# Router input turned by VectorE from the stored rows, and the router's product moved in front of the output projection

## The diff under test

- The router weights are loaded so that partition p holds channels 8p to 8p+7, the order in which `xs` holds the rows; a small tile `gainp` holds the gain in the same order.
- For tiles 0 to 6 `rows_norm` and the two bank reads of `rows_evac` are gone. `rows_turned` writes `hB` from `xs` with 16 VectorE transposes of 32 x 256 (squares of 32 x 32) behind `rows_store`.
- Tile 7 keeps the matmul against the diagonal matrix, with the raw rows read at a stride of 8 elements. The diagonal matrix is formed for tile 7 alone.
- `rows_logits(t-1)` now stands behind the last query block and the wait for the attention output's copies, in front of the output projection of tile t. The attention output's matmuls wait for the logits of the tile before the one they waited for.

```diff
@@ loads, SyncE
-            sp.dma_start(wrt[:, :, 0:NG], I["w_router_group"][0].rearrange("(k p) g -> p k g", p=P)).then_inc(sem("router_loaded"), 16)
+            sp.dma_start(wrt[:, :, 0:NG], I["w_router_group"][0].rearrange("(p k) g -> p k g", p=P)).then_inc(sem("router_loaded"), 16)
...
+            sp.dma_start(gainp, I["param_rows"][ROWS["norm_moe_w"][0]:ROWS["norm_moe_w"][0] + KT, :].rearrange("r c -> (r c)").rearrange("(p k) -> p k", k=KT)).then_inc(sem("router_loaded"), 16)
@@ TensorE
             def rows_norm(i):
-                pe.wait_ge(sem("xs_ready"), 18 + i + 1)
+                pe.wait_ge(sem("xs_ready"), 19)
                 pe.wait_ge(sem("o_ready"), i * 2 + 4)
+                pe.wait_ge(sem("lg_ready"), i)
...
-                        m = pe.matmul(banks[6 + q][:, k * P:(k + 1) * P], Xr[:, i, (4 * q + k) * P:(4 * q + k + 1) * P], rowdiag[i % 2],
+                        m = pe.matmul(banks[6 + q][:, k * P:(k + 1) * P], Xr[:, i, 4 * q + k:D:KT], rowdiag[i % 2],
...
                 m.then_inc(sem("pT_ps"), 1)
-                if t > 0:
-                    rows_norm(t - 1)
                 if not last:
-                    queries(t + 1, range(4, 6))
-                if t > 0:
-                    rows_logits(t - 1)
-                if not last:
-                    queries(t + 1, range(6, 7))
+                    queries(t + 1, range(4, 7))
                 pe.wait_ge(sem("pT_ready"), t * 2 + 2)
                 pe.wait_ge(sem("o_ready"), t * 2 + 2)
-                if t > 0:
-                    pe.wait_ge(sem("lg_ready"), t)
+                if t > 1:
+                    pe.wait_ge(sem("lg_ready"), t - 1)
...
                 if not last:
                     queries(t + 1, range(7, 8))
                 pe.wait_ge(sem("o_ready"), t * 2 + 4)
+                if t > 0:
+                    rows_logits(t - 1)
                 for h in range(2):
@@ VectorE
+            def rows_turned(i):
+                dve.drain()
+                for q in range(4):
+                    for b in range(4):
+                        m = dve.transpose(hB[32 * q:32 * q + 32, :, i * P + 32 * b:i * P + 32 * b + 32], xs[i % 2][32 * b:32 * b + 32, :, 32 * q:32 * q + 32])
+                m.then_inc(sem("hT_ready"), 2)
+
             def rows_evac(i):
-                for q in range(2):
-                    dve.wait_ge(sem("xsT_ps"), 2 * (18 + i) + q + 1)
+                dve.wait_ge(sem("router_loaded"), 144)
+                for q in range(2 if i == TT - 1 else 0):
+                    dve.wait_ge(sem("xsT_ps"), 2 * 18 + q + 1)
...
                     rows_store(t - 1)
+                    rows_turned(t - 1)
                     rows_evac(t - 1)
```

More of the change, by code:

```diff
@@ L306, in program @@
         gainrow = unit(42)
+        gainp = small[:, 48:56]
         ysb = [unit(48 + s)[0:CAP, :] for s in range(2)]
@@ L624, in load_down @@
                 sp.dma_start(WD[s], I["w_exp_down"][0, ds(e, 1)].rearrange("o (k p) n -> p (o k) n", p=P)).then_inc(sem("wd0") if s == 0 else sem("wd1"), 16)
-            sp.dma_start(wrt[:, :, 0:NG], I["w_router_group"][0].rearrange("(k p) g -> p k g", p=P)).then_inc(sem("router_loaded"), 16)
+            sp.dma_start(wrt[:, :, 0:NG], I["w_router_group"][0].rearrange("(p k) g -> p k g", p=P)).then_inc(sem("router_loaded"), 16)
             for g in range(NG):
-                sp.dma_start(wrt[:, :, NG + EPG * g:NG + EPG * g + EPG], I["w_router_expert"][0, g].rearrange("(k p) e -> p k e", p=P)).then_inc(sem("router_loaded"), 16)
+                sp.dma_start(wrt[:, :, NG + EPG * g:NG + EPG * g + EPG], I["w_router_expert"][0, g].rearrange("(p k) e -> p k e", p=P)).then_inc(sem("router_loaded"), 16)
             sp.dma_start(brt[:, 0:NG], I["b_router_group"].to_broadcast((P, NG))).then_inc(sem("router_loaded"), 16)
             sp.dma_start(brt[:, NG:NG + NE], I["b_router_expert"].rearrange("a g e -> a (g e)").to_broadcast((P, NE))).then_inc(sem("router_loaded"), 16)
+            sp.dma_start(gainp, I["param_rows"][ROWS["norm_moe_w"][0]:ROWS["norm_moe_w"][0] + KT, :].rearrange("r c -> (r c)").rearrange("(p k) -> p k", k=KT)).then_inc(sem("router_loaded"), 16)
             sp.dma_start(gainrow, I["param_rows"][ROWS["norm_moe_w"][0]:ROWS["norm_moe_w"][0] + KT, :].rearrange("(o k) d -> o (k d)", o=1).to_broadcast((P, D))).then_inc(sem("router_loaded"), 16)
@@ L1069, in rows_logits @@
             def rows_logits(i):
-                pe.wait_ge(sem("router_loaded"), 128)
+                pe.wait_ge(sem("router_loaded"), 144)
                 pe.wait_ge(sem("hT_ready"), 4 + 2 * (18 + i + 1))
@@ L1836, in _ @@
             dve.sem_inc(sem("x_attn"), 4)
-            moe_gain = cols("norm_moe_w").rearrange("p (k o) -> p k o", o=1)
+            moe_gain = gainp.rearrange("p (k o) -> p k o", o=1)
             def rows_diag(i):
                 dve.wait_ge(sem("ss_ready"), 18 + i + 1)
-                if i >= 2:
-                    dve.wait_ge(sem("xsT_ps"), 2 * (18 + i - 1))
                 dve.reciprocal(rstd[:, i:i + 1], rstd[:, i:i + 1])
                 dve.drain()
-                dve.tensor_scalar(rowdiag[i % 2], ident[:, :], rstd[:, i:i + 1], None, ALU.mult).then_inc(sem("xs_ready"), 1)
+                if i == TT - 1:
+                    dve.tensor_scalar(rowdiag[i % 2], ident[:, :], rstd[:, i:i + 1], None, ALU.mult).then_inc(sem("xs_ready"), 1)
             def rows_store(i):
                 dve.wait_ge(sem("xn_stored0") if i % 2 == 0 else sem("xn_stored1"), 16 * (i // 2) + 16)
-                dve.wait_ge(sem("router_loaded"), 128)
+                dve.wait_ge(sem("router_loaded"), 144)
                 natural = lambda v: v.rearrange("p (c k) -> p c k", k=KT)
```

## What the kernel has to compute

```python
    h = rmsnorm(x, norm_xattn_w[l])
    mem_n = rmsnorm(mem, norm_mem_w[l])
    x = x + memory_cross_attention(h, mem_n, w_q[l], w_k[l], w_v[l], w_o[l])
    h = rmsnorm(x, norm_moe_w[l])
    x = x + hierarchical_moe(h, w_router_group[l], b_router_group[l], ...)
...
def hierarchical_moe(h, w_rg, b_rg, w_re, b_re, w_gate, w_up, w_down):
    hf = h.reshape(-1, D_MODEL)
    logits1 = (hf @ w_rg).astype(jnp.float32) + b_rg
    ...
    logits2 = jnp.einsum('nd,gde->nge', hf, w_re).astype(jnp.float32) + b_re
```

## Baseline

| | before |
|---|---|
| median of three (lowest to highest) | 1857.6 us (1855.16 to 1859.64) |
| the profiled execution: its time, its span | 1856.94 us, 1855.3 us |
| busy share of the span: PE, DVE, ACT, POOL | 92%, 43%, 18%, 9% |
| chain that ended last: PE, DVE | 87%, 7% |
| one tile of attention in mid-stage (two score starts, 1009.62 to 1049.57 us) | 39.95 us |
| last tile of attention, from its scores to the start of the output projection | 24.8 us |

### Its profile

One profiled execution on the slowest core, in us unless ns is written; L12 is line 12 of the kernel. 1 busy time (PEld: TensorE's weight loads), 2 busy tenths in 40 slices (PEclk: granted clock), 3 DMA queues, 4 the chain that ended last, 5 costly groups with the idle time before them and its releaser, 6 DMA issues.

```text
span 1855.3 us, 42972 instructions
## 1 busy us (share of the span) xinstructions
PE 1707.5 (92%) x18830; PEld 1214.1 (65%) x18830; DVE 803.5 (43%) x1588; ACT 326.9 (18%) x591; POOL 173.7 (9%) x223
## 2 busy tenths in 40 slices
PE   7999999999998689999999998499999999999970
PEld 5454444998898244568778885387777777777740
DVE  3946766567664821110233333443333233333216
ACT  3124334121222220111222222000000000000002
POOL 3000000132221400000000000040000000000003
PEclk9999999899998899999999998699999999999995
DMA  5433110231132231523000002589999999999937
GB/s 202 153 120 130 34 37 15 67 76 40 48 76 93 91 136 34 193 90 107 12 12 13 23 12 103 210 278 389 387 396 402 395 404 396 395 402 394 392 133 271
DMA packets 92137, 332.17 MB, mean 179 GB/s; under 512 B 15766, under 2 KB 38412, under 8 KB 83180
## 3 DMA queue, kind: packets, MB, share of 16 engines
q1 hardware_dynamic: 78732, 279.03, 40.6%
q0 software_dynamic: 9600, 38.57, 6.2%
q10 hardware_dynamic: 3696, 12.98, 1.8%
HBM read 284.65 MB, written 40.66 MB: 175 GB/s over the span
## 4 chain that ended last, share of the span: by engine, by line
PE 87%; DVE 7%; issue 2%; DMA 1%; ACT 1%; DVEq 1%; SPq 0%; ACTq 0%; POOLq 0%
PE bank L1146 19%; PE bank L720 13%; PE bank L1167 13%; PE bank L1040 6%; PE bank L1120 6%; PE bank L1000 6%; PE bank L938 2%; PE bank L1112 2%; PE bank L949 2%; DVE arena L1513 2%; PE bank L1084 2%; PE bank L1026 1%; PE bank L946 1%; PE bank L1018 1%; DVE arena L2057 1%
## 5 line engine op out<-in xcount | busy, mean ns | idle before, releaser
L1146 PEld LDWEIGHTS bank<-arena 128*64 128x64 f32 x8448 | 353.4, 138 | 49.2 <-issue 32.2
L1146 PE MATMUL bank<-arena 128*64 128x96 f32 x8448 | 359.6, 248 | 23.9 <-DVE arena L2000 23.9
L720 PE MATMUL bank<-arena 128*128 128x512 f32 x576 | 249.8, 594 | 2.6 <-DVE arena L1508 1.8
L1167 PE MATMUL bank<-arena 128*96 128x512 f32 x528 | 234.5, 597 | 1.5 <-DVE arena L2023 1.5
L720 PEld LDWEIGHTS bank<-arena 128*128 128x128 f32 x576 | 108.9, 190 | 140.0 <-issue 140.0
L2000 DVE STREAM_TRANSPOSE arena<-arena 32x256 f32<-32x256 f32 x396 | 172.0, 434 | 19.7 <-DMA arena<-d_xn,itab 13.7
L1167 PEld LDWEIGHTS bank<-arena 128*96 128x96 f32 x528 | 83.5, 163 | 128.3 <-issue 122.8
L1040 PE MATMUL bank<-arena 128*128 128x128 f32 x1024 | 119.5, 276 | 1.1 <-DVE arena L1834 1.1
L1040 PEld LDWEIGHTS bank<-arena 128*128 128x128 f32 x1024 | 117.1, 192 | 2.2 <-issue 1.9
L2028 DVE COPY arena<-bank 96x512 f32<-96x512 f32 x33 | 22.7, 687 | 211.1 <-PE bank L1167 210.8
L1120 PE MATMUL bank<-arena 128*128 128x512 f32 x256 | 111.3, 593 | 1.2 <-ACT arena L1408 1.2
(11 more groups left out here) (329 smaller groups left out, 1998.4 us busy)
## 6 DMA issues: line engine op xcount, KB each, us to landing
arena<-in_w_exp_gate SPq DMA_DIRECT2D x33, 2048.0 KB, 22.3
arena<-in_w_exp_up SPq DMA_DIRECT2D x33, 2048.0 KB, 23.0
arena<-in_w_exp_down SPq DMA_DIRECT2D x33, 2048.0 KB, 22.6
d_y<-arena ACTq DMA_DIRECT2D x33, 384.0 KB, 8.9
arena<-in_w_in_tiles SPq DMA_DIRECT2D x18, 512.0 KB, 3.7
d_y<-arena POOLq DMA_DIRECT2D x1, 8064.0 KB, 37.2
arena<-in_x SPq DMA_DIRECT2D x4, 1024.0 KB, 8.5
arena<-in_w_mix_out SPq DMA_DIRECT2D x2, 2048.0 KB, 8.2
```

Of the source, the lines that this page charges most:

```text
L720: m = pe.matmul(banks[2 * s + h][:, :], wring[s][:, k, :], hT[:, k, 512 * h:512 * h + 512], start=(k == 0), stop=(k == KT - 1))
L1146: m = pe.matmul(bank[h:h + 64, f * CAP:(f + 1) * CAP], w[:, k, f * P + h:f * P + h + 64], xbT[s][:, k, :], start=(k == 0), stop=(k == KT - 1))
L1167: m = pe.matmul(banks[5 + h][0:CAP, :], hidT[:, k, :], WD[s][:, k, 512 * h:512 * h + 512], start=(k == 0), stop=(k == 3))
```

## Measured

New time over old: 0.9947, so faster.

The changed kernel took 1847.6 us, the median of 9 runs (1842.74 to 1851.1); the kernel before took 1856.91 us over 9 runs (1852.03 to 1860.05). The medians differ by 9.3 us. The ratio, taken over all the runs, is 0.9947, with a 95% interval of 0.9934 to 0.9960: 9.8 us less, between 7.4 and 12.3.

A forecast was written before the change was run, and what follows sets the result against it. TensorE alone was taken to bound the attention stage, 39.95 us a tile; 10.7 us from removed matmuls in tiles 1 to 6 plus 2.5 in tile 7 made 13.2 us less, 1844.4 us, between 1841 and 1851.

The forecast's parts named there:

- VectorE's new work hides behind TensorE's: Attention stage, tile 4: 16 VectorE transposes, 7.1 us, end near 1027.6, before the logits near 1031.9 us, some 4 us spare.
- strongest way to the other side: Attention stage: transposes take 0.95 us each at wider pitch, TensorE waits 3.8 us a tile, time about 1874 us; slower 0.04.
- Tile 7: Last attention tile, no queries to fill gaps: output projection starts near 1151.4 in place of 1154.23, about 2.5 us earlier.
- Behind it the chain to the experts stays: From tile 7's output projection to the expert stage: the chain of waits stays as it was.
- nothing given back: Expert stage: TensorE waits for no weights there, so the stage should give back none of the gain.

## Review

### Why the prediction was right, and where it was off

**The main cause.** TensorE sets the time in the attention stage, and the change takes 8 matmuls (16 instructions) off it in each of tiles 1 to 6, those that made the router's input by multiplying with a diagonal matrix. The tile went from 39.95 us to 38.16, by 1.79, which is just what these matmuls took; from tile 0 to tile 7 that makes 275.40 - 264.68 = 10.7 us. With the logits moved alone and the matmuls kept, the tile stayed at 39.95 us and the kernel took 0.9981 of the time before (0.997 to 0.9992). With the matmuls removed and the logits left in their old place the kernel took 1897.6 us, ratio 1.0226, as TensorE then stood waiting for VectorE 3.1 us a tile and ran at a low clock after that. So the removal brings the gain and the move lets the kernel keep it.

**VectorE's new work hides behind TensorE's: right.** I reckoned 16 transposes at 0.44 us, 7.1 us, with some 4 us to spare. They took 7.18 us at a median of 436 ns each, and 4.0 us were left in tile 4. The strongest way to the other side, transposes twice as slow for the wider pitch of their writes, did not come: 432 to 442 ns for all 112 of them.

**Tile 7: right in direction, too small.** I forecast that the output projection of the last tile would start 2.5 us earlier, and the trace shows 4.0 (24.76 us from the first score, then 20.74). The terms of that forecast give 1154.23 - 1151.4 = 2.8 us, not 2.5. The rest of the miss lies in two terms taken as the kernel before ran them, partly at a low granted clock (0.50 and 0.84 in two windows): the attention output at 6.2 us and the logits with the ranks at 3.0. They took 5.46 and 1.98 + 0.44, the logits in a stretch where the granted clock was 1.00. By the run that moves the logits alone, 2.8 of the 4.0 us are the move's. The transposes still ended before TensorE came to the logits, but only just, at 1139.75 us against 1140.09; ScalarE's copy of the attention output was what TensorE waited for.

**"Behind it the chain to the experts stays": this step failed.** The forecast gave the work behind tile 7's output projection no change, and had no term for the stride. Tile 7 still makes its normed rows by the matmul, and the new channel order makes it read the raw rows at a stride of 8 elements. That took 4.22 us in place of 2.05. The 2.05 us had been hidden beside VectorE's 2.01 us of rows for the store; the 4.22 us outlast them, and the logits start 2.0 us later for it. The logits then ran at a granted clock of 0.50, 3.60 us in place of 2.25, and from the start of the output projection to the end of the ranks the stretch grew by 3.1 us. In the kernel before with this order alone, all eight tiles strided, the tile in mid-stage grew by 2.0 us, the kernel took 1870.69 us (ratio 1.0081), and the last stretch grew by 3.3 us. I had read the stride in the diff as a mere change of names. In the changed kernel the clock fell to 0.50 while the strided matmuls ran (near 1161 us), in the kernel before only within the logits (near 1175.7 us, 4.6 us after the first of these matmuls, against 1.7). Why it fell sooner was not tested.

**The sum.** From the first score to the end of the last ranks: 10.7 + 4.0 - 3.1 = 11.6 us less (323.29 to 311.65). The runs say 9.8 us, between 7.4 and 12.3. The profiled executions differ by 9.4, among it 3.0 us in which the changed kernel came later to the attention stage. Nothing ties that to the change: the three profiled kernels with the new loads came to the first score after 851.3, 853.6 and 857.1 us, the two without them after 854.1 and 859.0. The 1.6 us less from the ranks to the first expert matmul are not in my terms either: the gather of the tokens took 10.15 us in the profiled execution of the kernel before and 8.4 to 8.7 us in the four others, with or without the change. The expert stage took 0.8 us more, which lies within the 650.0 to 652.0 us of the five executions; there it stays with the forecast, nothing given back. The forecast of 13.2 us less was too high by the 3.1 us behind tile 7, of which 1.5 us were made up by a tile 7 that was sized too small. That these two misses partly cancel is luck; the 10.7 us are not.

**The wait and its price.** For the changed kernel with the logits put back in their old place I expected 1866 to 1873 us: a wait of 3.0 us in each tile, counted once. It took 1897.6 us. The wait was 3.13 us, but behind it the granted clock stood at 0.50 for some 6.7 us in most tiles, and 16 matmul instructions that took 1.79 us took 3.6. Against the changed kernel a wait of 3.1 us cost 6.6 us a tile, the mean of six (304.14 us from tile 0 to tile 7 against 264.68). Against the kernel before, the whole kernel took 42 us more. The same slip is in the prediction's strongest way to the other side: it counted a wait of 3.8 us a tile as 3.8 us, and put that case at 1874 us. That case did not come, but the waits of 3.1 us alone led to 1897.6.

### What to carry to other kernels

Where one engine fills the chain of waits without a gap, count what a change takes off that engine, and give the work to another engine only together with a place in the order far enough behind it: here the same transposes were worth a ratio of 0.9947 with the consumer moved and 1.0226 without. Look in the diff for operands whose stride changes, even where no work is added, and ask of the last tile, which has nothing to hide behind. In the middle of TensorE's work a wait is to be priced at more than its length, as the granted clock can fall behind it: here 3.1 us of waiting cost 6.6.

### What was not expected of the hardware

- A wait of 3.13 us on TensorE in mid-stage passed at a granted clock of 1.00 and was followed, 1.1 us after its end, by some 6.7 us at 0.50, in which 16 matmul instructions took 3.76 us against 1.95. Behind six waits of the same length the low stretch lasted from 3.3 to 10 us.
- Float32 weights read at a step of 32 bytes took 335 ns a load (median of 128) against 192 ns for contiguous ones, and 8 such matmuls 3.81 us against 1.79, at a granted clock of 1.00.
- The 32 x 256 float32 transposes took 436 ns (median of 112) with a pitch of 1024 elements between the written groups, and 435 ns (mean of 396) in the expert stage with 96.
